# Gate biases in a fused two-layer decoder kernel: added by GpSimd, or by an accumulating transfer

## The diff under test

Each of the four adds of GpSimd becomes a transfer that GpSimd's queue issues: it reads the bias row from device memory and adds it onto the partition of `acc`. It waits for the same last piece of `ada_w` as the add did. ScalarE's three loads of bias rows and their semaphore go. TensorE waits for `bias_in` at 16 per gate, as transfers signal 16.

```diff
-        gate_mm, gate_ok, s_bias, bias_in = sem("gate_mm"), sem("gate_ok"), sem("s_bias"), sem("bias_in")
+        gate_mm, gate_ok, bias_in = sem("gate_mm"), sem("gate_ok"), sem("bias_in")
...
+            ada_b_rows = ada_b.rearrange("l (s n) -> (l s) n", s=6)
+
             def gate_bias(n):
+
                 l, w = gates[n]
-                seg = slice((3 * w + 2) * D, (3 * w + 3) * D)
-                pool.wait_ge(s_bias, 48)
-                pool.wait_ge(freed, ada_no[(l, (3 * w + 2) // 2, DC - 1)] + 1)
-                pool.tensor_tensor(acc[32 * n:32 * n + 1, seg], acc[32 * n:32 * n + 1, seg],
-                                   rows[32 * n:32 * n + 1, :], ALU.add).then_inc(bias_in, 1)
-                pool.wait_ge(bias_in, n + 1)
+                seg = 3 * w + 2
+                pool.wait_ge(freed, ada_no[(l, seg // 2, DC - 1)] + 1)
+                pool.dma_start(acc[32 * n:32 * n + 1, seg * D:(seg + 1) * D], ada_b_rows[6 * l + seg:6 * l + seg + 1],
+                               accum_op=ALU.add).then_inc(bias_in, 16)
+                pool.wait_ge(bias_in, 16 * (n + 1))
...
-            ada_b_rows = ada_b.rearrange("l (s n) -> (l s) n", s=6)
-            for n in (1, 2, 3):
-                l, w = gates[n]
-                row = 6 * l + 3 * w + 2
-                act.dma_start(rows[32 * n:32 * n + 1, :], ada_b_rows[row:row + 1]).then_inc(s_bias, 16)
...
-                pe.wait_ge(bias_in, n + 1)
+                pe.wait_ge(bias_in, 16 * (n + 1))
```

## The program it belongs to

```python
cond = jax.nn.silu(c)
for layer in range(DEPTH):                       # DEPTH = 2, D_MODEL = 1024, SEQ = 256
    mod = (cond @ ada_w[layer] + ada_b[layer])[:, None, :]
    sh_m, sc_m, g_m, sh_f, sc_f, g_f = jnp.split(mod, 6, axis=-1)
    ...
    x = x + g_m * _rmsnorm(y, gn[1])             # y: the token mixer
    h = _rmsnorm(x, gn[2]) * (1.0 + sc_f) + sh_f
    ...
    x = x + g_f * _rmsnorm(y, gn[3])             # y: dense SwiGLU, then top-2-of-8 experts
```

## The kernel as it stood

| | |
|---|---|
| time, median of 3 runs | 845.44 us (845.31 to 848.55) |
| the profiled execution's own span | 844.3 us |
| PE (TensorE matmul) busy | 813.6 us, 96% |
| DVE (VectorE) busy | 698.3 us, 83% |
| ACT (ScalarE) busy | 540.0 us, 64% |
| POOL (GpSimd) busy | 36.8 us, 4% |
| chain that ended last, by engine | PE 82%, DVE 9%, ACT 4%, DMA 2%, issue 2% |
| bytes moved | 283.78 MB, mean 336 GB/s |

### Profiler output for the unedited kernel

One profiled execution on the slowest core, in us unless ns is written; L12 is line 12 of the kernel. 1 busy time (PEld: TensorE's weight loads), 2 busy tenths in 40 slices (PEclk: granted clock), 3 DMA queues, 4 the chain that ended last, 5 costly groups with the idle time before them and its releaser, 6 DMA issues.

```text
span 844.3 us, 12504 instructions
## 1 busy us (share of the span) xinstructions
PE 813.6 (96%) x4698; PEld 720.5 (85%) x4698; DVE 698.3 (83%) x583; ACT 540.0 (64%) x562; POOL 36.8 (4%) x48
## 2 busy tenths in 40 slices
PE   4999999999999999999999999999999999999994
PEld 4999788999999887898888888888888888888883
DVE  4788797798888976779468898988989898898988
ACT  5336845543434423756476787979788797979774
POOL 1000010010000101000002000000000000000111
PEclk9899999999999999999989999999999999999998
DMA  8999686489899997379946999999999999999991
GB/s 339 412 355 375 223 303 241 149 319 384 338 343 379 374 368 287 123 284 419 421 173 254 398 345 421 351 414 378 371 414 347 417 343 420 355 411 385 367 395 50
DMA packets 46527, 283.78 MB, mean 336 GB/s; under 512 B 5887, under 2 KB 5890, under 8 KB 19866
## 3 DMA queue, kind: packets, MB, share of 16 engines
q1 hardware_dynamic: 41002, 269.06, 82.5%
q0 software_dynamic: 3312, 12.06, 3.5%
q10 hardware_dynamic: 2176, 2.15, 0.8%
HBM read 258.08 MB, written 25.17 MB: 335 GB/s over the span
## 4 chain that ended last, share of the span: by engine, by line
PE 82%; DVE 9%; ACT 4%; DMA 2%; issue 2%; SPq 0%; DVEq 0%; ACTq 0%
PE ps L2119 10%; PE ps L2120 10%; PE ps L2124 10%; PE ps L1666 6%; PE ps L1668 6%; PE ps L1669 6%; PE ps L2136 5%; PE ps L2137 5%; PE ps L2142 5%; DVE w_lo L1011 4%; PE ps L1631 3%; PE ps L1633 3%; PE ps L1632 3%; DMA ring<-in_ada_w 2%; PE ps L1692 1%
## 5 line engine op out<-in xcount | busy, mean ns | idle before, releaser
L1465 DVE TENSOR_TENSOR w_lo<-ring,w_hi 128x2048 fp32r<-128x2048 f32 (+1 forms) x96 | 209.7, 2201 | 34.8 <-ACT w_hi L886 34.0
L553 ACT ACTIVATE w_hi<-ring 128x2048 fp32r<-128x2048 f32 (+1 forms) x58 | 110.2, 1900 | 156.1 <-PE ps L1669 101.2
L886 ACT ACTIVATE w_hi<-ring 128x2048 fp32r<-128x2048 f32 (+1 forms) x96 | 175.8, 1840 | 20.7 <-PE ps L2124 13.0
L1011 DVE TENSOR_TENSOR w_lo<-ring,w_hi 128x2048 fp32r<-128x2048 f32 (+1 forms) x58 | 139.6, 2406 | 43.9 <-ACT w_hi L553 43.8
L1666 PE MATMUL ps<-hT_hi,w_hi 128*128 128x256 f32 x512 | 146.2, 286 | 3.4 <-DVE hT_lo L1084 2.3
L1668 PE MATMUL ps<-hT_lo,w_hi 128*128 128x256 f32 x512 | 145.0, 283 | 0.0
L1669 PE MATMUL ps<-hT_hi,w_lo 128*128 128x256 f32 x512 | 144.9, 283 | 0.0
L1666 PEld LDWEIGHTS ps<-hT_hi,w_hi 128*128 128x128 f32 x512 | 98.4, 192 | 4.7 <-issue 3.9
L2119 PE MATMUL ps<-w_hi,xe_hi 128*128 128x512 f32 (+1 forms) x256 | 98.3, 384 | 0.6 <-DVE xe_lo L1546 0.6
L1668 PEld LDWEIGHTS ps<-hT_lo,w_hi 128*128 128x128 f32 x512 | 98.4, 192 | 0.2 <-issue 0.2
L1669 PEld LDWEIGHTS ps<-hT_hi,w_lo 128*128 128x128 f32 x512 | 98.3, 192 | 0.0
(11 more groups left out here) (345 smaller groups left out, 1428.5 us busy)
## 6 DMA issues: line engine op xcount, KB each, us to landing
ring<-in_moe_w_gu SPq DMA_DIRECT2D x64, 1024.0 KB, 6.4
ring<-in_ada_w SPq DMA_DIRECT2D x48, 1024.0 KB, 6.6
ring<-in_moe_w_down SPq DMA_DIRECT2D x40, 1024.0 KB, 7.8
ring<-in_moe_w_gu SPq DMA_DIRECT2D x32, 768.0 KB, 8.6
ring<-in_ffn_w_gu SPq DMA_DIRECT2D x22, 1024.0 KB, 6.1
ring<-in_sb_w_in SPq DMA_DIRECT2D x12, 1024.0 KB, 6.7
ring<-in_ffn_w_down SPq DMA_DIRECT2D x11, 1024.0 KB, 6.7
x_rows<-blank SPq DMA_DIRECT2D x1, 8704.0 KB, 27.7
```

Source lines behind the costliest of these rows:

```text
L553: act.activation(w_hi[m % 2][:, 0:cols_n], ring[n % R][:, 0:cols_n], ACT.Copy).then_inc(hi_done, 1)
L886: act.activation(m_hi[k % NB][:, 0:n_c], ring[(N0 + k) % R][:, 0:n_c], ACT.Copy).then_inc(hi_done, 1)
L1011: dve.tensor_tensor(w_lo[m % 2][:, 0:cols_n], ring[n % R][:, 0:cols_n], w_hi[m % 2][:, 0:cols_n].bitcast(F32), ALU.subtract).then_inc(free ...
L1465: dve.tensor_tensor(m_lo[k % NB][:, 0:n_c], ring[(N0 + k) % R][:, 0:n_c], m_hi[k % NB][:, 0:n_c].bitcast(F32), ALU.subtract).then_inc(free ...
```

## On the chip

Run time stayed within half a per cent, down by 0.36%.

| | before | after |
|---|---|---|
| time, median of 22 runs each | 845.56 us | 843.14 us |
| ratio of after to before, 95% interval | | 0.9964 [0.9951, 0.9977] |
| the profiled execution's own span | 844.3 us | 840.4 us |
| DVE busy | 698.3 us | 690.8 us |
| PE busy | 813.6 us, 96% | 812.2 us, 97% |

The ratio means 1.9 to 4.1 us saved, 3.0 us at its middle; the two medians differ by 2.4 us.

The account below looks back on a forecast made before the run. TensorE, busy for 96% of the span, was taken to bound the kernel. Its waits of 0.81, 0.57, 0.67 and 0.38 us sum to 2.43 us; 845.44 less 2.4 gives 843.0 us, range 841.6 to 845.4 us.

Parts of the forecast that it names:

- neither the add nor the transfer is waited for: GpSimd's bias adds: first reading matmul at 136.0 us, some 28 us after the first add; a 6 to 9 us transfer lands in time.
- issuing a transfer takes 0.54 to 0.59 us and holds VectorE by less than the slack: GpSimd's four transfers, issue time taken from its other plain transfers; TensorE's slack behind VectorE is over 1 us each time.
- TensorE's recorded idle time, 0.81, 0.57 and 0.67 us, comes back behind adds two to four: TensorE waiting for w_lo: each add holds VectorE about 2 us, slack absorbs most, and TensorE stands idle for the rest.
- the bound: TensorE's four waits, 0.81, 0.57, 0.67 and 0.38 us, sum to 2.43 us, the most that can come back.
- 0.38 us from the first add: TensorE's wait some 25 us behind the first add, put down to it since VectorE had worked without a pause since.
- nothing from the three loads of bias rows that leave ScalarE's queue: Their 2.12 us of issuing stood ahead of a copy that waited another 2.16 us for its weights: no gain.
- The forecast's rival: Building accumulating transfers holds VectorE like the adds or longer, 4 KB additions obstruct ring loads: about 846.5 us; no separate chance.

## Looking back

### Why the prediction was right, and which terms were off

**The main cause.** The change saved 3.0 us (1.9 to 4.1) because GpSimd's adds no longer hold VectorE. The adds started at 104, 183, 278 and 324 us. The step of VectorE that forms `w_lo` took 4.0 to 4.5 us beside an add (L487) and takes 2.29 us with the transfers, and TensorE waited for it behind the second, third and fourth. With adds twice as long the same step took 6.2 to 6.7 us and the kernel 13.6 us more; with each add replaced by three fills of a row in SBUF that read nothing, 2.96 us of GpSimd's time together, the step took 2.29 us and the kernel was at 843.29 us, as fast as with the transfers (843.14 us).

**It is a taking of turns.** In the kernel before, the second add ran from 182.86 us for 2.41 us, that is to 185.27; `w_lo` was started at 183.04 and ended at 187.42, which is 2.15 us later than the add: it did nearly all of its 2.28 us of work behind it. At all four adds, and at the four of doubled length, `w_lo` ends 2.14 to 2.16 us behind the add. At the first add it also went the other way: VectorE's `stick_lo`, another instruction with two inputs in SBUF, started at 104.02 us, took its usual 1.75 us, and the add that was started at 104.27 us took 3.79 instead of 2.41 us. In these rows whoever starts first keeps the other out to the end. The Trainium skill, SBUF — State Buffer, section "SBUF: two separate sides", says this of the port pair that VectorE and GpSimd share: "an exclusive lock, not a bandwidth split"; these rows agree. Its section "Who interferes with whom" adds that a VectorE instruction with two inputs in SBUF contends with a GpSimd instruction that reads SBUF and not with one that only writes it; the run with the fills agrees, 2.29 us under 2.96 us of fills.

**Predicted: neither the add nor the transfer is waited for.** Right. The transfers land 4.7 to 5.4 us after issue, and the matmul that reads the first one starts at 135.9 us, over 25 us after it has landed; the others have over 20 us.

**Predicted: issuing a transfer takes 0.54 to 0.59 us and holds VectorE by less than the slack.** The issue takes 0.74 to 1.04 us, somewhat more, and holds VectorE not at all: `w_lo` took 2.29 us beside three of them, and `stick_lo` its 1.75 us beside the first.

**Predicted: TensorE's recorded idle time, 0.81, 0.57 and 0.67 us, comes back behind adds two to four, and with 0.38 us from the first the sum of 2.43 us is the most that can.** Right in mechanism, too small in size: 1.04, 0.81 and 0.92 us came back, 0.23 to 0.25 us more each, and the 2.77 us in all are over the bound. The idle time in the trace was taken for the whole pause. But a matmul's recorded length runs past the point at which the next can start. TensorE's timeline before, at the second add:

```profile
186.35 0.28 PE L1668 MATMUL ps<-hT_lo,w_hi 128*128 128x256 f32 x1
186.47 0.28 PE L1669 MATMUL ps<-hT_hi,w_lo 128*128 128x256 f32 x1
187.56 0.36 PE L1666 MATMUL ps<-hT_hi,w_hi 128*128 128x256 f32 x1 [0.81 <-DVE w_lo L1011]
187.76 0.28 PE L1668 MATMUL ps<-hT_lo,w_hi 128*128 128x256 f32 x1
187.88 0.28 PE L1669 MATMUL ps<-hT_hi,w_lo 128*128 128x256 f32 x1
```

The last matmul ahead of the pause starts at 186.47 us and is recorded as 0.28 us long, while its neighbours start every 0.12 us; the next starts at 187.56. The pause is 187.56 less 186.47 less 0.12, or 0.97 us, where the idle time says 0.81. The matmul behind the pause is slower too, 0.36 instead of 0.28 us, and the next starts 0.19 us after it (187.565 to 187.757) instead of 0.12. These 0.07 us more make the 1.04 us. The same count gives 0.81 and 0.92 us at the other two.

**Predicted: 0.38 us from the first add.** TensorE waited 0.38 us for a `w_lo` at 130.4 us, some 25 us behind the first add, and VectorE had worked almost without a pause in between, so the wait was put down to the add. This step failed: it gave nothing. With the transfer in place of the first add alone the ratio to the kernel before is 0.9999 [0.9979, 1.0020], and TensorE's wait is still 0.36 us. VectorE's time in between is not its own: once it got 2.2 us back, it waited 1.34 us for `w_hi` and 0.77 us for a product of TensorE that it copies. TensorE had no gap of over 0.2 us from the add to that wait in the kernel before, so the stretch was as long as before. The two misses partly cancel, by luck: 2.43 us were summed, 2.77 us came in the starts.

**Predicted: nothing from the three loads of bias rows that leave ScalarE's queue.** Right. With them put back into the changed kernel it took 843.44 us, ratio 0.9971 to before.

**The forecast's rival, that building the transfers holds VectorE as the adds did, and that their additions get in the way of the loads into the ring,** is refuted. The first half falls by the 2.29 us. The second shows nowhere: between 90 and 350 us the changed kernel has no wait of TensorE over 0.3 us that the kernel before has not, and with fills, which move nothing, the kernel is as fast (843.29 us). The predicted 843.0 us met 843.14 us; that it met so closely owes something to the two misses and to the scatter of the runs, whose interval for the saving is 1.9 to 4.1 us.

### What to carry to other kernels

A tiny instruction of an almost idle engine can cost time on a busy one: look for single instances of a well-known group that take almost twice their usual length, and for what GpSimd does in those microseconds. Then price it at the engine that bounds: here 1.7 to 2.1 us of VectorE's time were worth 0.8 to 1.0 us where TensorE waited, and 2.2 us were worth nothing where it did not. For the size of a pause, take the starts of the instructions around it and not only the recorded idle time. A wait far behind the disturbance is not a gain in hand; check first that nothing between them waits for the bounding engine.

### What the runs showed that was not expected

In the kernel whose adds took twice as long, TensorE's waits for `w_lo` were about 3 us, and its granted clock fell in three places that were at 1.00 in the kernel before: at about 150 us, and right behind two of the three long waits (0.72 over 194 to 200 us and over 293 to 299 us, but 1.00 over 342 to 348 us behind a wait of 2.86 us). That cost 1.5 to 1.6 us beyond each of those two waits, so 8.7 us of waiting became 13.5 us of delay by 360 us. This is one profiled execution; its four timed runs had a mean granted clock of 0.981 to 0.984, those of the kernel before 0.984 to 0.991. Whether the fall at 150 us belongs to the longer adds is open: the kernel with transfers and with ScalarE's loads put back, which has no adds, had one there too.
